# Prompt attention: where the next unit's scores are issued

## The diff under test

`steps` says behind which group (`at`) the chunks of the next unit are scored, and behind which evacuation (`later`) ScalarE takes their exponentials. For units of tiles 1 and 0 the first two chunks ("sel" and "cmp") now go ahead of the unit's first transposes (step -1) and "win" behind the first group; ScalarE takes "sel" and "cmp" right behind the first evacuation and "win" behind that of the spread. For the other units the divisor is one more, which moves chunks a step forward: with 4 groups and 4 chunks from steps 0, 1, 2, 3 to 0, 0, 1, 2; with 3 groups and 4 chunks from 0, 0, 1, 2 to 0, 0, 1, 1; with 3 and 3 from 0, 1, 2 to 0, 0, 1; with 2 and 3 they stay at 0, 0, 1.

```diff
+SHORT = 1
@@ steps
         ch = chunks(u + 1)
+        if shape(u)[0] <= SHORT:
+            return n, {-1: ch[:2], 0: ch[2:]}, {0: ch[:2], n: ch[2:]}
         at = {}
         for j, kind in enumerate(ch):
-            at.setdefault(j * n // len(ch), []).append(kind)
+            at.setdefault(j * n // (len(ch) + 1), []).append(kind)
@@ in_turn
         n, at, _ = steps(u)
+        in_turn += [(u + 1, kind) for kind in at.get(-1, [])]
@@ tensor
             n, at, later = steps(u)
+            for kind in at.get(-1, []):
+                score(u + 1, kind)
@@ vector
             n, at, later = steps(u)
+            for kind in at.get(-1, []):
+                reduced(u + 1, kind)
             weights(u)
```

## The computation

```python
s_c = einsum(qc, ck) * SCALE + bias;   p_c = masked_softmax(s_c, ...)   # 32 compressed blocks
s_s = einsum(qc, k_g) * SCALE + b_s;   p_s = masked_softmax(s_s, ...)   # selected blocks
s_w = einsum(qc, w_rows_k) * SCALE + bias; p_w = masked_softmax(s_w, ...) # window of 512
o = gc[..., 0:1] * (p_c @ cv) + gc[..., 1:2] * (p_s @ v_g) + gc[..., 2:3] * (p_w @ w_rows_v)
```

## The kernel as it stood

| what | value |
|---|---|
| time, median of 3 (lowest to highest) | 2022.91 us (2016.83 to 2026.89) |
| profiled execution: its time, its span | 2020.08 us, 2018.4 us |
| TensorE matmuls (PE) busy | 1918.6 us, 95% |
| VectorE (DVE) busy | 871.1 us, 43% |
| ScalarE (ACT) busy | 584.4 us, 29% |

### Its profile

How to read it: one execution, slowest core, us unless ns; L and a number is a source line. 1 busy time by engine, 2 the same in 40 slices (tenths; PEclk the granted TensorE clock), 3 DMA queues, 4 the chain that set the end, 5 groups by cost and what they waited for, 6 DMA issues and landing times.

```text
span 2018.4 us, 38014 instructions
## 1 busy us (share of the span) xinstructions
PE 1918.6 (95%) x15625; PEld 1743.9 (86%) x15625; DVE 871.1 (43%) x1701; ACT 584.4 (29%) x1203; POOL 150.8 (7%) x214
## 2 busy tenths in 40 slices
PE   5999999999786999889999999999999999999999
PEld 4778756666574898789999999999999999999998
DVE  6323156666312476642223334654244424442443
ACT  6224165666412144341112232211111111111121
POOL 2200000011120232300000000000000000000000
PEclk8999999999797999999999999999999999999999
DMA  7521662000166310222221042111111111111112
GB/s 238 86 71 50 254 159 78 2 2 2 29 191 245 97 35 25 76 77 79 79 70 48 22 116 74 42 47 42 56 43 42 40 54 52 42 40 55 44 50 87
DMA packets 164891, 148.18 MB, mean 73 GB/s; under 512 B 7769, under 2 KB 152138, under 8 KB 163698
## 3 DMA queue, kind: packets, MB, share of 16 engines
q1 hardware_dynamic: 156852, 126.39, 20.8%
q0 software_dynamic: 6208, 17.67, 3.5%
q10 hardware_dynamic: 1696, 2.22, 0.4%
HBM read 120.54 MB, written 29.99 MB: 75 GB/s over the span
## 4 chain that ended last, share of the span: by engine, by line
PE 56%; DVE 0%; DMA 0%; ACT 0%; issue 0%; DVEq 0%; SPq 0%
PE psum L245 18%; PE psum L247 18%; PE psum L246 18%; PE psum L855 0%; DMA out_y_prompt<-ys 0%; PE psum L845 0%; PE psum L805 0%; PE psum L750 0%; DVE ys L721 0%; DVE hl L684 0%; DVE hid L680 0%; ACT hh L516 0%; DVE x2b L729 0%; DVEq L569 0%; DVEq L720 0%
## 5 line engine op out<-in xcount | busy, mean ns | idle before, releaser
L245 PE MATMUL psum<-xgh,ring_wh 128*128 128x344 f32 x1056 | 337.8, 320 | 0.0
L247 PE MATMUL psum<-xgh,ring_wl 128*128 128x344 f32 x1056 | 337.4, 320 | 0.0
L246 PE MATMUL psum<-xgl,ring_wh 128*128 128x344 f32 x1056 | 337.2, 319 | 0.0
L245 PE MATMUL psum<-xh,ring_wh 128*128 128x344 f32 x672 | 223.6, 333 | 6.9 <-DVEq L569 4.8
L247 PE MATMUL psum<-xh,ring_wl 128*128 128x344 f32 x672 | 216.4, 322 | 0.0
L246 PE MATMUL psum<-xl,ring_wh 128*128 128x344 f32 x672 | 216.2, 322 | 0.0
L245 PEld LDWEIGHTS psum<-xgh,ring_wh 128*128 128x128 f32 x1056 | 198.6, 188 | 0.1
L246 PEld LDWEIGHTS psum<-xgl,ring_wh 128*128 128x128 f32 x1056 | 198.4, 188 | 0.1
L247 PEld LDWEIGHTS psum<-xgh,ring_wl 128*128 128x128 f32 x1056 | 198.5, 188 | 0.0
L245 PE MATMUL psum<-hh,ring_wh 128*128 128x344 f32 (+2 forms) x456 | 146.4, 321 | 2.0 <-DVEq L682 1.6
L247 PE MATMUL psum<-hh,ring_wl 128*128 128x344 f32 (+2 forms) x456 | 145.8, 320 | 0.0
(11 more groups left out here) (442 smaller groups left out, 3507.8 us busy)
## 6 DMA issues: line engine op xcount, KB each, us to landing
ring_raw<-in_w_in SPq DMA_DIRECT2D x28, 512.0 KB, 4.1
ring_raw<-in_w_gate SPq DMA_DIRECT2D x22, 512.0 KB, 3.8
ring_raw<-in_w_up SPq DMA_DIRECT2D x22, 512.0 KB, 3.9
ring_raw<-in_w_down SPq DMA_DIRECT2D x24, 384.0 KB, 3.4
cmp_pages<-in_cache_kv SPq DMA_DIRECT2D x64, 128.0 KB, 2.2
raw_n<-in_w_in SPq DMA_DIRECT2D x24, 256.0 KB, 2.8
xh_copy<-xh SPq DMA_DIRECT2D x1, 4128.0 KB, 17.5
xl_copy<-xl SPq DMA_DIRECT2D x1, 4128.0 KB, 27.7
```

What stands on the lines that cost most here:

```text
L245: pe.matmul(out, wh, xh, start=(first and k == 0), stop=False)
L246: pe.matmul(out, wh, xl, start=False, stop=False)
L247: mm = pe.matmul(out, wl, xh, start=False, stop=(last and k == n - 1))
```

## On the chip

Change in run time: -0.92%.

The kernel after took 2001.97 us (median of 4, 1997.8 to 2005.8), the kernel before beside it 2024.9 us (median of 4). The ratio is 0.9908 with a 95% interval from 0.9888 to 0.9927: 0.92% faster, between 0.73% and 1.12%. (The two medians of four alone would give 1.13%. Twenty later executions of the kernel before have a median of 2019.3 us, which would give 0.86%.) The profiled executions differ by 17.3 us (spans 2018.4 and 2001.1 us).

The account below looks back on a forecast made before the run. TensorE was taken to pace the long tiles, a circle of waits tile 0. Savings of 2 to 6 us in tile 0 and 1.5 us in tile 1 gave 3.5 to 7.5 us, likely 6: 2016.5 us, range 2009 to 2024.

Parts of the forecast that it names:

- the likeliest case, no change beyond 0.5%: Whole kernel: time within 0.5% of before, chance 0.75, against 0.2 for faster and 0.05 for slower.
- the circle of waits in tile 0: Tile 0: ScalarE and TensorE wait on each other, 7.16 us a unit; breaking this saves 2 to 6 us in three units.
- What a unit of tile 0 would take: Tile 0, after the change: 4.5 to 5 us a unit at full clock, about 6 us if it still falls.
- Its sum for ScalarE: Tile 0: ScalarE's own work is 0.6 + 2.6 = 3.2 us a unit.
- the hand-over: Tile 0: one hand-over between engines is left in each unit, about 0.8 us.
- TensorE's own work: Tile 0: TensorE's matmuls in a unit take near 4 us at full clock.
- The lower end: Tile 0: only 2 us saved in three units if the clock stays low.
- That tile 1 gains 1.5 us, the visible wait alone: Tile 1, four units: only a wait of some 0.4 us each goes, 1.5 us.
- That the long tiles gain almost nothing because TensorE is busy 49.3 of 50 us: Long query tiles: TensorE sets the pace, so scoring chunks one step earlier removes almost nothing.
- That four wide reductions ahead of VectorE's second evacuation could cost 8 us: Tiles 6 and 7, eight units: TensorE held up 1 us or more each, 8 us lost, 2025 us; slower had chance 0.05.
- That what follows attention starts that much sooner: Behind attention: later work starts earlier by what attention saves, 3.5 to 7.5 us.

## Afterwards

### Why the prediction was wrong

The time fell further than predicted, to 2001.97 us, below the range of 2009 to 2024 us, and the likeliest case, no change beyond 0.5%, did not come. In attention the change saves 17.3 us by the traces, against 3.5 to 7.5 us predicted: 9.3 us in query tile 0, 2.7 us in tile 1 and 5.3 us in tiles 7 to 2. The main cause, with 9.3 us, is what the prediction named, the circle of waits in tile 0 with the low clock behind it, only larger; the other is a gain in the long tiles that it denied. With the new placing of tiles 1 and 0 alone attention got 12.0 us shorter and the kernel took 0.9929 of the time before; with the larger divisor alone the long tiles got 5.3 us shorter, and the kernel took 0.9976. From the 2022.91 us that the prediction started from, 17.3 us lead to 2005.6 us, below the range too. That start was a high draw of three: twenty later executions of the kernel before have a median of 2019.3 us, from which 17.3 us lead to 2002.0 us.

**That a circle of waits paces tile 0: right.** TensorE scored the next unit only behind its transposes, ScalarE waited for that, and the next transposes waited for ScalarE. Scores and exponentials ahead of that opened it.

**What a unit of tile 0 would take: mis-sized.** The prediction gave 4.5 to 5 us at full clock and 2 to 6 us saved in three units. Its own unit times, 7.16 us against 4.5 to 6 us, would have given 3.5 to 8 us; and 7.16 us stood for all three, which took 6.75, 6.46 and 5.28 us. A unit took 3.59 us, at full clock throughout, and the three together got 8.1 us shorter. Its sum for ScalarE, 3.2 us, was good; the hand-over that it put at 0.8 us measured 0.53 us, and TensorE's own work, put near 4 us, fits into 3.59 us. The lower end was weighed with a clock that might still fall; it did not. A run of the old order with idle transposes in TensorE's gaps kept the granted clock at 1.00 and showed the shares: 2.4 to 3.0 us of the 9.3 us are the low clock, 6.3 to 6.9 us the circle, good to about 1 us. About two thirds of the whole come already when ScalarE alone takes two of the three exponentials earlier (5.8 us in tile 0 with the scores left in place); the rest needs the scores ahead of the transposes.

**That tile 1 gains 1.5 us, the visible wait alone: mis-sized.** It gained 2.7 us. A wait of some 0.4 us a unit is what the trace lists for TensorE; the four units shrank by 0.47 to 0.83 us.

**That the long tiles gain almost nothing because TensorE is busy 49.3 of 50 us: wrong, and the step that failed most.** They gained 5.3 us, with the same instructions. Busy time of matmuls, whose ends are modelled, does not say that the engine is at its limit: in a unit of tile 6 that counts as busy almost throughout, the distance from one spread to the next shrank from 11.23 to 10.82 us. The Trainium skill, Perfetto Trace Analysis, Identifying the Most-Contended Engine, says that the busy share of matmuls is not a good measure of how near TensorE is to its limit, and names the busy share of the weight loads as one that is; the trace agrees, as weight loads were busy only 33.95 of the 50 us from 300 to 350 us. The prediction also read too little of the list of waits: the 5.6 us for window exponentials all lie in tiles 2 to 0, while four other waits of TensorE, 2.3 us in tiles 6 and 5 that the list gives no releaser for, fell to 0.2 us. The hidden wait was at the seam of two units: the window chunk was scored last, so its exponentials stood ahead of the next unit's first evacuation on ScalarE, and VectorE waited for them too before it evacuated. Moving the window chunk one group earlier in tiles 7 to 3, and nothing else, brought 4.1 of the 5.3 us. What brings the other 1.2 us is not shown.

**That four wide reductions ahead of VectorE's second evacuation could cost 8 us: a real danger that did not come.** With only the "sel" chunk pulled to the first group in tiles 7 and 6, attention took 1.0 us longer in those tiles, and TensorE's listed waits in the long tiles grew from 3.5 to 5.9 us. With the whole change they are 1.3 us.

**That what follows attention starts that much sooner: right.** The two spans differ by 17.3 us, as attention does. The stretches ahead of the first spread and behind the last one differ by 0.7 us each, one up and one down, in this pair; over all eight traces they vary by 5 and 6 us, so that this close match is partly luck.

### What to carry to other kernels

When engines work in a fixed order, ask of each look-ahead piece not only whether it is done in time but what stands behind it in every engine's queue: the last piece of the next unit can hold up that unit's first evacuation. Judge a seemingly saturated TensorE by the distance between equal instructions of successive units, not by its busy share, and take for the mark an instruction that the change does not itself move: by ScalarE's evacuation of the spread, which it moves, the long tiles would have gained 6.6 us instead of 5.3 us. In the shortest units, work out a circle of waits at both levels of the clock: here a unit of the old order took 5.67 us at a granted clock of 1.00, and up to 7.42 us at 0.50.

### What the hardware showed that I had not expected

The length of a stage repeats to 0.02 us where the order is the same and the clock stays up: tiles 7 to 2 took 216.81, 216.79, 216.80 and 216.80 us in four executions of different kernels, while whole executions of one kernel scatter by 10 us (2016.83 to 2027.31 us). So a stage read from one trace settles what the medians barely tell apart; moving the "sel" chunk alone cost 0.99 us in the long tiles, a tenth of that scatter. Where the clock falls this does not hold: tile 0 in one and the same order took 21.98 to 24.09 us in four kernels.

With ten idle transposes in a unit's gaps, none longer than 1.1 us, the granted clock read 1.00 (2.4 GHz) where it had been 0.66 and 0.62, that is partly at 1.2 GHz. The same twelve matmuls of the spread take 0.88 us at full clock and 1.55 us behind the fall. The Trainium skill, TensorE: Matmul & The Clock Gate, Part 4: PE-mode transpose, says that the full clock does not engage for transpose mode. Here the clock held with transposes as the only work added, and transposes took part in it: in the kernel before, two transposes of the window's probabilities in a row took 0.44 us ahead of the fall and 0.69 us behind it. So in this kernel's mix of work they did run faster at the full clock. The trace lists them as matmuls and does not say in which mode they ran, so a stretch of transposes alone stays untested here.
